# Second block of a two-block network: first norms, turned rows and latent products tile by tile, the overflow flag read early, one spread and the turned queries moved

## What was changed

Five things are altered. The norm of the first block's end, the norm of the second's start, the turning and the latent products go tile by tile, with the second tile's turning between the first tile's two latent products' jobs. TensorE, ScalarE and VectorE read the overflow flag into a register before the experts' rounds, and branch on the register after them. Spread 8 moves from behind the dilated queries' second half to behind the turned latents. The turned rotary queries (`q_peT`) move from behind that second half (`dil_q0_0_1`) to ahead of it. The order in which ScalarE evicts and VectorE waits follows.

```diff
-        def more_tokens(eng):
+        def overflow_flag(eng):
             eng.wait_ge(signal("overflow_known"), 1)
-            return eng.If(eng.value_load(overflow[0:1, 0:1], min_val=0, max_val=1) > 0)
+            return eng.value_load(overflow[0:1, 0:1], min_val=0, max_val=1)
...
+            more_tokens = overflow_flag(pe)
             gather_first("moe_first", signal("moe_picked"), CAP)
...
-            with more_tokens(pe):
+            with pe.If(more_tokens > 0):
...
             in_one(modulation(10))
-            transpose_tokens("h3T", h, "h3_ready")
-            for k in range(4):
-                pe.wait_ge(*emptied(job("h3T", k)))
-            for i in range(2):
-                for t in range(TT):
-                    o = begin(job("lat", 2 * i + t))
...
+            for t in range(TT):
+                transpose_tokens("h3T", h, "h3_ready", (t,))
+                if t:
+                    latent(1, 0)
+                for half in range(2):
+                    pe.wait_ge(*emptied(job("h3T", 2 * t + half)))
+                latent(0, t)
+            latent(1, 1)
             in_one(modulation(11))
             in_one(channel_job("dil_q0", 0, 0, hT))
...
+            spread(8)
             for k in range(4):
                 pe.wait_ge(*emptied(job("latT", k)))
...
-            in_one(channel_job("dil_q0", 0, 1, hT))
-            spread(8)
             for t in range(TT):
                 pe.wait_ge(signal("q_pe_ready"), t + 1)
                 o = begin(job("q_peT", t))
...
+            in_one(channel_job("dil_q0", 0, 1, hT))
...
# ScalarE
             for t in range(TT):
                 rstd_of(6 + t, t)
+                if t:
+                    take_h3T(0)
                 act.wait_ge(signal("x_b1_ready"), t + 1)
                 root_mean_square(t, t, [(x[:, t, :], mv, D)])
...
+            take_lat(0, 0)
+            take_h3T(1)
+            take_lat(1, 0)
+            for t in range(TT):
+                if t:
+                    take_lat(0, 1)
+                    take_lat(1, 1)
                 root_mean_square(2 + t, t, [(lat[:, t, 0:Q_RANK], mv, Q_RANK), (lat[:, t, wide(Q_RANK, KV_RANK)], mv2, KV_RANK)])
...
# VectorE
-            dve.wait_ge(signal("params_in"), 64)
-            for t in range(TT):
-                norm_stats(6 + t, t, y_sum)
-                normalize(x, 6 + t, t, params[:, 0, :], params[:, 1, :], (signal("x_b1_ready"), t + 1), y_sum)
...
-            rms_modulated(0, "h3_ready")
+            dve.wait_ge(signal("params_in"), 64)
+            for t in range(TT):
+                norm_stats(6 + t, t, y_sum)
+                normalize(x, 6 + t, t, params[:, 0, :], params[:, 1, :], (signal("x_b1_ready"), t + 1), y_sum)
+                rms_modulated(0, "h3_ready", (t,))
             add_row(10)
```

More of the change, by code:

```diff
@@ L552, in build_program @@
         plan_unit(10)
-        jobs("h3T", 4)
-        jobs("lat", 4)
+        for t in range(TT):
+            jobs(f"h3T_{t}", 2)
+            if t:
+                jobs("lat_1_0", 1)
+            jobs(f"lat_0_{t}", 1)
+        jobs("lat_1_1", 1)
         load_chunk("lat_0", w_in2, wide(0, BANK), job("lat", 1))
@@ L561, in build_program @@
         jobs("latT", 4)
+        plan_spread(8)
         jobs("q_nope", 4)
@@ L567, in build_program @@
         kv_loads = [load(A["w_ukv_2"][0].rearrange("(c p) n -> p c n", p=P)[:, :, wide(i * 1024, 1024)], (2, 1024), job("v_mla", 2 * i + 1)) for i in range(2)]
+        jobs("q_peT", 2)
         jobs("dil_q0_0_1", 1)
         q0_reader.append(job("dil_q0", 1))
-        plan_spread(8)
-        jobs("q_peT", 2)
         MLA_UNITS = MLA_HEADS * TT
@@ L855, in _ @@
             fetch_moe()
-            with more_tokens(sp):
+            with sp.If(overflow_flag(sp) > 0):
                 more_rounds()
@@ L1554, in _, with latent @@
             in_one(modulation(10))
-            transpose_tokens("h3T", h, "h3_ready")
-            for k in range(4):
-                pe.wait_ge(*emptied(job("h3T", k)))
-            for i in range(2):
-                for t in range(TT):
-                    o = begin(job("lat", 2 * i + t))
-                    for c, w in pieces(f"lat_{i}") if t == 0 else chunks(f"lat_{i}"):
-                        mm = pe.matmul(o[:, 0:w.shape[-1]], hT[:, c, wide(t * P, P)], w, start=(c == 0), stop=(c == KC - 1))
-                    end(mm)
+            def latent(i, t):
+                o = begin(job("lat", 2 * i + t))
+                for c, w in pieces(f"lat_{i}") if t == 0 else chunks(f"lat_{i}"):
+                    mm = pe.matmul(o[:, 0:w.shape[-1]], hT[:, c, wide(t * P, P)], w, start=(c == 0), stop=(c == KC - 1))
+                end(mm)
+            for t in range(TT):
[6 more added lines that the diff above has]
+            latent(1, 1)
             in_one(modulation(11))
@@ L1940, in moe_round @@
                     take_round(f"T{p}", hidT[:, 4 * p:4 * p + 4, :].rearrange("p c t -> p (c t)"))
+            more_tokens = overflow_flag(act)
             for R in moe_rounds:
                 moe_round(R)
-            with more_tokens(act):
+            with act.If(more_tokens > 0):
                 step.last = None
@@ L1963, in _, with take_h3T, take_lat @@
             logs_and_exps()
+            def take_h3T(t):
+                for half in range(2):
+                    take(job("h3T", 2 * t + half), hT[:, 4 * half:4 * half + 4, wide(t * P, P)], src=lambda o: o.rearrange("p (c t) -> p c t", c=4))
+            def take_lat(i, t):
+                w = min(BANK, LAT - i * BANK)
+                take(job("lat", 2 * i + t), lat[:, t, wide(i * BANK, w)], src=lambda o: o[:, 0:w])
             for t in range(TT):
                 rstd_of(6 + t, t)
+                if t:
+                    take_h3T(0)
                 act.wait_ge(signal("x_b1_ready"), t + 1)
                 root_mean_square(t, t, [(x[:, t, :], mv, D)])
[L1968 to L1974, removed]
+            take_lat(0, 0)
+            take_h3T(1)
+            take_lat(1, 0)
             for t in range(TT):
+                if t:
+                    take_lat(0, 1)
+                    take_lat(1, 1)
                 root_mean_square(2 + t, t, [(lat[:, t, 0:Q_RANK], mv, Q_RANK), (lat[:, t, wide(Q_RANK, KV_RANK)], mv2, KV_RANK)])
@@ L1981, in _ @@
             take(job("dil_q0", 0), q_dilT[0][:, 0:2, :], src=two_tiles)
+            for n in range(2):
+                take(job("mod8", n), mod[:, 2, wide(n * BANK, BANK)])
             for j in range(4):
@@ L1988, in _ @@
                 take(job("v_mla", j), v_mla[:, t, wide(half * BANK, BANK)])
-            take(job("dil_q0", 1), q_dilT[0][:, 2:4, :], src=two_tiles)
-            for n in range(2):
-                take(job("mod8", n), mod[:, 2, wide(n * BANK, BANK)])
             for t in range(TT):
                 take(job("q_peT", t), q_peT[:, :, wide(t * P, P)], src=lambda o: o.rearrange("p (c t) -> p c t", c=4))
+            take(job("dil_q0", 1), q_dilT[0][:, 2:4, :], src=two_tiles)
             def take_next(g):
@@ L2480, in _ @@
             step(v.tensor_tensor, mod[:, 1, :], mod[:, 1, :], mix_gain, ALU.mult)
+            more_tokens = overflow_flag(dve)
             for R in moe_rounds:
@@ L2486, in _ @@
                 dve.wait_ge(*emptied(moe_last.at(MOE_ENDS[-1]) - j))
-            with more_tokens(dve):
+            with dve.If(more_tokens > 0):
                 more = Turn(dve, sem("more_dve_step"))
@@ L2539, in rotate @@
                 return d2, one, two
-            for i in range(4):
-                dve.wait_ge(*emptied(job("lat", i)))
             dve.wait_ge(signal("sin_ready"), 1)
             for t in range(TT):
+                for i in range(2):
+                    dve.wait_ge(*emptied(job("lat", 2 * i + t)))
                 d2, one, two = rotate(k_pe[:, t, 0:ROPE].unsqueeze(1), lat[:, t, LAT - ROPE:LAT].unsqueeze(1), t, 1)
```

## The program it belongs to

```python
# end of first_block
x = layer_norm(DEEPNORM_ALPHA * x + (1.0 + gt2) * y, ln2_g[l], ln2_b[l])
...
# second_block
h = rmsnorm(x, g_norm_mix[l]) * (1.0 + sc1) + sh1
c_q, c_kv, k_pe, dil, gates = jnp.split(h @ w_in[l], split_at, axis=-1)
o_a = mla_attention(c_q, c_kv, k_pe, ...)   # q from rmsnorm(c_q) @ w_uq, kv from rmsnorm(c_kv) @ w_ukv,
                                            # rope on q_pe and k_pe
for gi, (win, dd) in enumerate(DIL_GROUPS):
    o_g, lse_g = dilated_band_attention(...)
```

## Where the time went without the edit

| what | value |
|---|---|
| time, median of 3 | 2143.76 us (2142.66 to 2144.46) |
| the profiled execution's own time | 2143.5 us |
| its span | 2141.7 us |
| PE busy over the span | 1616.5 us (75%) |
| mean granted TensorE clock | 0.873 |
| 687 to 696 us: PE busy, granted clock | 6.16 of 9.00 us, 0.69 |
| 696 to 702 us: PE busy, granted clock | 4.20 of 6.00 us, 0.50 |
| 702 to 706 us: PE busy, granted clock | 4.00 of 4.00 us, 0.50 |
| 706 to 726 us: PE busy, granted clock | 20.00 of 20.00 us, 1.00 |
| 784 to 860 us: PE busy, granted clock | 73.66 of 76.00 us, 1.00 |
| the chain that ended last | PE 62%, DMA 32%, DVE 3%, ACT 2% |

### Profiler output for the unedited kernel

The page is one execution under the profiler, slowest core; times in us unless marked ns, Lnnn a source line. Parts: engine busy times, 40 slices in busy tenths (PEclk is TensorE's granted clock), DMA queues, the critical chain, the costliest instruction groups (busy, mean ns, idle before and its releaser), DMA issues.

```text
span 2141.7 us, 19636 instructions
## 1 busy us (share of the span) xinstructions
PE 1616.5 (75%) x8021; PEld 829.8 (39%) x8021; DVE 419.9 (20%) x912; ACT 283.1 (13%) x632; POOL 60.3 (3%) x79
## 2 busy tenths in 40 slices
PE   6999999899998999999999644664365545545545
PEld 3774654344442677686644311311131111211111
DVE  5521642432213122121325200000000000000001
ACT  6211222110001222121233100000000000000000
POOL 2000000000000100111100000000000000000000
PEclk9999999989999999999999767877787777777777
DMA  9999332849997642344527499999999999999996
GB/s 354 336 365 348 105 100 79 343 164 421 427 428 293 225 176 100 133 143 138 175 75 287 197 428 428 428 427 429 427 428 427 428 427 428 427 428 428 427 428 265
DMA packets 104236, 670.53 MB, mean 313 GB/s; under 512 B 8227, under 2 KB 10984, under 8 KB 71120
## 3 DMA queue, kind: packets, MB, share of 16 engines
q1 hardware_dynamic: 100000, 657.63, 75.4%
q0 software_dynamic: 3712, 11.11, 1.6%
q10 hardware_dynamic: 432, 0.49, 0.1%
HBM read 661.86 MB, written 7.34 MB: 312 GB/s over the span
## 4 chain that ended last, share of the span: by engine, by line
PE 62%; DMA 32%; DVE 3%; ACT 2%; SPq 1%; issue 1%; DVEq 0%; ACTq 0%
PE psum L1099 14%; PE psum L1088 12%; DMA ring<-in_w_up 11%; DMA ring<-in_w_down 11%; PE psum L1695 10%; DMA ring<-in_w_gate 9%; PE psum L1434 5%; PE psum L1466 3%; PE psum L1351 2%; PE psum L1402 2%; PE psum L1054 2%; PE psum L1180 1%; PE psum L1473 1%; PE psum L1562 1%; SPq L786 1%
## 5 line engine op out<-in xcount | busy, mean ns | idle before, releaser
L1695 PE MATMUL psum<-work,prob 128*32 128x512 f32 x1024 | 290.9, 732 | 162.3 <-DMA ring<-in_w_up 87.2
L1695 PE MATMUL psum<-ring,prob 128*32 128x512 f32 x1024 | 291.0, 732 | 143.1 <-DMA work<-in_w_up 83.1
L1099 PE MATMUL psum<-ring,hT 128*128 128x512 f32 x672 | 306.3, 602 | 5.0 <-ACT hT L181 4.2
L1088 PE MATMUL psum<-hT,ring 128*128 128x256 f32 x1152 | 270.5, 381 | 1.6 <-ACT probT L181 0.8
L1088 PEld LDWEIGHTS psum<-hT,ring 128*128 128x128 f32 x1152 | 210.7, 190 | 36.2 <-issue 8.0
L1695 PE MATMUL psum<-work,hT 128*32 128x512 f32 x512 | 143.0, 721 | 82.7 <-DMA ring<-in_w_down 82.7
L1695 PE MATMUL psum<-ring,hT 128*32 128x512 f32 x512 | 143.0, 721 | 54.4 <-DMA work<-in_w_down 51.0
L1099 PEld LDWEIGHTS psum<-ring,hT 128*128 128x128 f32 x672 | 123.8, 193 | 138.6 <-issue 132.6
L1695 PEld LDWEIGHTS psum<-work,prob 128*32 128x32 f32 x1024 | 70.8, 131 | 267.2 <-issue 267.2
L1695 PEld LDWEIGHTS psum<-ring,prob 128*32 128x32 f32 x1024 | 71.0, 131 | 248.3 <-issue 247.3
L181 ACT ACTIVATE work<-psum 128x512 f32<-128x512 f32 (+2 forms) x99 | 57.0, 576 | 650.2 <-PE psum L1709 313.9
(11 more groups left out here) (334 smaller groups left out, 1430.0 us busy)
## 6 DMA issues: line engine op xcount, KB each, us to landing
work<-in_w_up SPq DMA_DIRECT2D x40, 2048.0 KB, 20.1
ring<-in_w_up SPq DMA_DIRECT2D x40, 2048.0 KB, 19.9
ring<-in_w_gate SPq DMA_DIRECT2D x38, 2048.0 KB, 18.8
work<-in_w_gate SPq DMA_DIRECT2D x38, 2048.0 KB, 19.6
work<-in_w_down SPq DMA_DIRECT2D x38, 2048.0 KB, 20.2
ring<-in_w_in SPq DMA_DIRECT2D x72, 1024.0 KB, 7.5
ring<-in_w_down SPq DMA_DIRECT2D x34, 2048.0 KB, 21.1
ring<-in_w_mod SPq DMA_DIRECT2D x24, 1024.0 KB, 12.5
```

The lines of the kernel that those rows point to most:

```text
L1088: mm = pe.matmul(o[:, wide(j * S, S)], w[:, ch], actT[:, c, :], start=(c == 0), stop=(c == KC - 1))
L1099: mm = pe.matmul(o, lhs, w, start=(c == 0), stop=(c == KC - 1))
L1695: mm = pe.matmul(o[wide(i * CAP2, CAP2), :], lhs(chunks_per * piece + c, i), R.slot(l + i, (chunks_per, width))[:, c, wide(b * BANK, BANK) ...
```

## Expected

TensorE was taken to set the pace from around the change to the second block's experts. 4.9 - 1.0 = 3.9, plus 0.6, minus 1.5 gave 3.0 us gained: 2140.8 us, range 2136.8 to 2143.4.

## Measured

New time over old: 0.9972, so close to no change.

The kernel after the change takes 2136.42 us (median of 17 runs, 2131.00 to 2139.57) against 2142.66 us for the kernel before on the same chip (17 runs, 2136.01 to 2144.85). The ratio is 0.9972 with a 95% interval of 0.9963 to 0.9981, that is 4.1 to 7.9 us less. The first three runs of the kernel before had a median of 2143.76 us.

What follows compares the result with a forecast made beforehand.

Steps and rivals of the forecast that it cites:

- the main mechanism: Behind the first block's experts: the first tile no longer waits for the second; first latent product about 5.7 us earlier.
- 0.6 for the early flag: At the branch behind the experts: reading the flag early adds up to 1 us; 0.6 entered in the sum.
- 1.0 off for the turned queries: Ahead of the dilated queries' second half: turned queries move the loads' trigger 1.04 us later relative to the work before.
- 1.5 off for the wait and the clock at the attention's start: First attention's start: 2.5 us charged for the fallen clock, 1 of it hidden in the second load's wait.
- the sum: Whole kernel: 3.9 + 0.6 - 1.5 = 3.0 us gained, the 3.9 being 4.9 - 1.0.
- Its first term: At the second modulation, behind the latent products: about 4.9 us sooner through the tile-by-tile order.
- a head at half clock for the latent products: Latent products' start: half clock stays there; with one more turning it cuts 5.7 us to about 4.9.
- 2 us of half clock for the first tile's turning: Between modulation 10 and the latent products: turning takes two half-clock microseconds, putting the first latent product near 696.
- ScalarE's eviction: Ahead of the first latent product: evicting the first turned tile takes one half-clock microsecond.
- the spread moved into that wait: TensorE's wait for the turned latents: the moved spread falls into it and costs nothing.
- The foreseen idle time of about 4 us: First attention's start: the 7.8 us load interval holds 3 us less work, so TensorE idles about 4 us in one piece.
- second wait for the load's other piece: First attention's start: the second load's wait hides 1 us of the 2.5 us clock charge.

Runs made afterwards that it cites:

- all eight traces: Kernel before and kernel after, two traces each, plus tile order alone, early flag alone, flag late again and queries put back; stretches 97.49 to 105.25 us.
- the repeat: The kernel after, unaltered, traced and timed a second time against the kernel before: 2137.32 us against 2142.44, ratio 0.9976 (0.9964 to 0.9987).

## Review

### Why the prediction was wrong

The main cause of the measured gain is the tile-by-tile order. TensorE used to wait until both tiles were normed, turned and evicted; it now multiplies the first tile while VectorE and ScalarE norm the second. With that order alone the latent products started 13.55 us after the end of the first block's experts in place of 19.48. The stretch from there to the first run of 16 fill products in the first attention took 97.8 us in place of 102.65 or 105.25 us in two traces of the kernel before, and the kernel took 2134.22 us against 2140.54. Reading the overflow flag early, alone, gave 2139.62 us against 2140.54, a ratio whose interval holds 1. The other moves added nothing that was measured: the whole change has a stretch of 98.8 and 98.7 us, 1 us more than the tile order alone, and the timings do not tell the two apart.

**The direction and the main mechanism were right.** The prediction said that a shift behind the experts reaches the end, since TensorE sets the pace up to the second block's experts. From the end of that stretch to the output projection's products at 1146 us all eight traces show 361.2 us. A shift does pass through this part undiminished.

**The size missed.** 3.0 us were forecast, as 4.9 us sooner at the second modulation behind the experts (modulation 11, right behind the latent products), 0.6 for the early flag, 1.0 off for the turned queries and 1.5 off for the wait and the clock at the attention's start. Measured were 6.2 us (4.1 to 7.9), and 5.1 (2.8 to 7.7) in the repeat. The forecast time of 2140.8 us lay 4.4 over the measured 2136.42, which is 0.4 under the range. About 1.1 us of this is the base: the kernel before had 2143.76 us in its first three runs and 2142.66 in seventeen. The step that failed is the sum. Its first term was mis-sized (7.1 us came in place of 4.9), and it took one trace of the kernel before for that kernel's fixed length. Its other errors partly cancel: against that one trace the stretch shrank by 3.84 us, close to the forecast of 3.0, but out of 7.1 for the tile order, 0.5 lost with the flag, 1.4 lost at a load and 1.5 lost at the attention's start.

**The head's gain was set too low.** The forecast was 4.9 us at the second modulation, plus the flag's 0.6. Measured from the experts' end, that modulation started 7.1 us sooner with the tile order alone (33.54 in place of 40.69) and 6.7 us sooner with the whole change (34.02). The forecast kept a head at half clock for the latent products; with the tile order alone there was none: 1.00 was granted from 696 to 708 us, and the first 16 products took 7.10 us. The prediction had also charged 2 us of half clock for the first tile's turning; it took 1.16 us, for it now follows the modulation at once, at the end of which the clock has come back (with the whole change 1.00 granted from 688 to 692 us). In the kernel before TensorE stood for 2.74 us between the two, the clock fell again, and the same turning took 1.97 us. ScalarE's eviction, for which about 1 us was charged, kept TensorE waiting for 1.32 us with the tile order alone and for 2.38 with the whole change.

**The early flag's gain did not last.** With the flag read early the latent products start at 12.34 us, with the tile order and the late read at 13.54 and 13.55: 1.2 us, and 0.6 were forecast. But in all three traces that have both the tile order and the early read the clock fell behind the wait for the eviction, and the first 16 latent products took 8.80 us; in the two with the late read they took 7.10 and 7.11. At the query products the early read stands at 49.75 us and the late one at 49.44 and 49.52, so nothing was left. Why the clock fell behind 2.4 us of waiting in the one group and not behind 2.20 or 1.32 in the other stays open. The branch itself still costs TensorE 3.8 us. The Trainium skill (Runtime: NRT & Kernel Launch, section "Instruction fetch mechanics") says that a taken branch to a target outside the instructions at hand stalls the engine until they are fetched. This fits the trace, where 3.8 us of "issue" are left on TensorE once the flag is in a register, and 0.4 on VectorE; no run here looked at the fetch itself.

**One trace of the kernel before was taken as its fixed length.** TensorE waits 2.35 us for the turned latents, and the prediction counted the spread moved into that wait as worth nothing, since the first trace shows full clock behind the wait. In a second trace of the same kernel the clock fell there, the 48 query products behind took 12.29 us in place of 10.60, the latent products 22.24 in place of 21.29, and the stretch was 105.25 us in place of 102.65. With the early flag alone the query products took 12.28. In the four traces with the spread inside the wait, 0.6 us of idle time was left and they always took 10.60. Against the mean of the two traces of before (103.95) the mean of the two of after (98.75) is 5.2 us shorter, which lies within both timed intervals. That the spread keeps the clock up is not shown: the clock fell in two traces of four without it and in none of four with it, the spread was not moved alone, and the tile order alone, which lacks it, was timed no slower than the whole change. The Trainium skill (TensorE: Matmul & The Clock Gate, section "Part 1: The HAM clock gate") says that for one and the same kernel the number of cold products at the kernel's start, and how long one takes, vary from run to run. The two traces of before show a scatter of this kind in the middle of a kernel, 10.60 and 12.29 us for the same 48 products behind the same 2.35 us wait.

**Something is handed back, though not quite where it was put.** The forecast charged 1.0 us for the queries turned ahead of the dilated queries' second half, and 1.5 for the wait and the clock at the attention's start. From the end of the value products to the 16 fill products the kernel before needed 17.8 us in both traces, the whole change 19.3 and 19.2, and the change with the turned queries put back behind that half 18.8. So 1.4 to 1.5 us are lost there, not 2.5, and the move itself accounts for about 0.5. The foreseen idle time of about 4 us came (4.34) and the clock was at half behind it (0.50 granted from 772 to 774 us): the first 16 fill products took 5.09 us where 3.65 is their time at full clock. No second wait for the load's other piece followed. But the long wait was not needed for the fall. With the tile order alone TensorE had waited only 1.28 us there, and the clock fell all the same (0.57 granted from 774 to 776 us, 5.38 us for the 16 products); that kernel needed 18.55 us for the part, so half of the loss comes without any of the later moves. Why the clock held in the kernel before, behind the same 1.28 us, stays open.

**One loss was not foreseen.** The load of the dilated queries' first half waits for the second tile's 512-wide latent job, and that job now stands behind the first tile's 192-wide one. It was issued only 4.1 us sooner in the stretch (31.5 in place of 35.6), while the product that needs it came 6.7 sooner. TensorE waited 1.06 us inside that product, which took 8.5 us in all in place of 7.1: 1.4 us lost.

**The remaining scatter is not the change's.** The profiled spans differ by 8.6 us, of which 3.84 lie in the stretch. The experts' end moved between 677.1 and 682.4 us over eight traces, from 678.9 to 682.3 in two traces of the kernel before. The part behind the stretch moved between 1353.1 and 1356.8 us; 1.7 of it is a half-clock spell at 1146 us that only one of the eight traces shows.

### What to carry to other kernels

When one engine's long products wait for a short chain over several tiles on others, start the products on the first tile, and then look at every load whose slot is freed by a job that has moved: it must be issued earlier by as much as its reader. Look also at the evictions that the first tile needs: here ScalarE did one only after a step of the second tile, and TensorE stood for 2.38 us. Small jobs of TensorE that have no deadline can stand in its waits (here a spread left 0.6 us of idle time out of 2.35); whether that keeps the clock up cannot be read from one trace, for the clock may or may not fall there. Before a range of a few microseconds is given, compare parts of two traces of the same kernel, and expect the whole to move by as much as the change.

### What was not expected of the hardware

- The same kernel on the same inputs, traced twice, differed by 1.69 us at one 2.35 us wait and by 3.4 us at the experts' end (682.27 and 678.91), with the same instructions. From 302 to 308 us the first of them was granted 0.72 and the second 1.00.
- Reading the flag early shortens VectorE's idle time at the branch by 0.8 us (1.25 to 0.43) and TensorE's by 1.2 us (4.98 to 3.80), and brings the first latent product forward by 1.2 us. But with the tile order the clock then fell behind the next wait in three traces of three, which cost 1.7 us (8.80 in place of 7.10 us for 16 products). TensorE's branch over the unused loop still takes 3.8 us (4.9 to 5.0 with the late read in three traces, 4.4 in one).
- After 4.34 us without work, in the first trace of after, the clock was at half, and the 16 products behind took 5.09 us where 3.65 is usual. After only 1.28 us without work it fell at the same place with the tile order alone (5.38 us for the 16), and it held there in the kernel before (1.00 granted from 776 to 786 us).
